# Dummy products of ones on TensorE, in PSUM banks that nobody reads, ahead of four kinds of waits in a decoder trunk

## The edit

A helper `keep_clock` issues n products of ones (weights 128x128, moving operand 128x256, float32) into a PSUM region that nobody reads before it is overwritten; it sets and awaits no semaphore. The helper runs: seven products ahead of the eight sums of x squared in the seven norms of `stage_trunk` (four ahead of an MLP, three ahead of a projection); six after each of those norms, ahead of the MLP or of the next mixer's first projection; six ahead of the output transposes in the last layer; and, in the NSA prompt stage (two layers), four ahead of the first transposes of each group with i == 0 (four groups in a layer). The norm of the first stage gets none. The data path is otherwise the same.

```diff
--- before.py
+++ after.py
@@ -399,8 +399,15 @@
             act.sem_inc(s.m_moved.sem, 4)
             s.m_moved.given += 4
 
-        def rms_pe(pe, squared, summed, bank):
-
+        def keep_clock(pe, out, n):
+
+
+            for _ in range(n):
+                nc.tensor.matmul(out, ones[:, 0:128], ones[:, :], start=True, stop=True)
+
+        def rms_pe(pe, squared, summed, bank, ahead=0):
+
+            keep_clock(pe, PS[:, bank, 0:256], ahead)
             for t in range(DT):
                 pe.wait_ge(squared.sem, squared.at(t + 1))
                 ins = nc.tensor.matmul(PS[:, bank, 0:T], ones[:, 0:128], sq[:, t, :], start=t == 0, stop=t == DT - 1)
@@ -1577,6 +1584,8 @@
                             x = 5 * n + g
                             if x >= 2:
                                 pe.wait_ge(pt_taken.sem, pt_taken.at(x - 1))
+                            if i == 0 and g == 0:
+                                keep_clock(pe, PS[:, 5 + x % 2, 0:256], 4)
                             pe.wait_ge(probs_ready.sem, probs_ready.at(x + 1))
                             if g == 0:
                                 for h in range(GRP):
@@ -3233,10 +3242,12 @@
                 @block.tensor
                 def _(pe):
                     proj_pe(pe)
-                    rms_pe(pe, s0.x_squared, s0.x_summed, 1)
+                    rms_pe(pe, s0.x_squared, s0.x_summed, 1, 7)
+                    keep_clock(pe, PS[:, 2, 0:256], 6)
                     mlp_pe(pe)
                     if mixer:
-                        rms_pe(pe, s1.x_squared, s1.x_summed, 3)
+                        rms_pe(pe, s1.x_squared, s1.x_summed, 3, 7)
+                    keep_clock(pe, PS[:, 2, 0:256] if mixer else PS[:, 3, 0:256], 6)
                     next_pe(pe)
 
                 @block.scalar
```

## The program it belongs to

```python
D_MODEL = 1024; SEQ = 256; DEC_BATCH = 8; DEPTH = 4; D_FF = 4096

def _rmsnorm(x, g):
    y = x32 * lax.rsqrt(jnp.mean(x32 * x32, axis=-1, keepdims=True) + NORM_EPS)
    return (y * g).astype(x.dtype)

for i in range(DEPTH):
    ...
    hp = _rmsnorm(xp, norm_gains[i, 0]) * (1.0 + scp_m) + shp_m      # norm ahead of the mixer
    mp, ... = mixer(hp, ...)                                         # NSA, HGRN2, SSD, NSA
    xp = xp + gtp_m * _rmsnorm(mp, norm_gains[i, 1])
    hp = _rmsnorm(xp, norm_gains[i, 2]) * (1.0 + scp_f) + shp_f      # norm ahead of the MLP
    xp = xp + gtp_f * _rmsnorm(_sq_relu_mlp(hp, w_mlp_in[i], w_mlp_out[i]), norm_gains[i, 3])
    # the same for xs, the sample tokens
```

## Baseline

| | |
|---|---|
| time, median of 3 executions | 2681.06 us (2676.51 to 2683.15) |
| the profiled execution: own time / span | 2678.29 us / 2676.5 us |
| TensorE matmul busy (PE) | 2421.2 us, 90% of the span |
| TensorE weight loads (PEld, overlap PE) | 2052.4 us, 77% |
| VectorE (DVE) / ScalarE (ACT) busy | 1332.2 us, 50% / 734.4 us, 27% |
| DMA queue q1, share of 16 engines' span | 52.4% |
| granted TensorE clock, mean | 0.914 |
| PE waits, L406 on ScalarE's squares L487 | 24.7 us, 7 times, longest 3.5 us |
| PE waits, L1588 on ScalarE L1698 | 20.9 us, 12 times, longest 3.2 us |
| PE waits, L591 on ScalarE's hT L494 | 11.8 us, 4 times, longest 3.0 us |
| PE waits, L1040, L2127, L2580 on VectorE's hT L473 | 2.9 us, once each |
| PE waits, L824 on VectorE's xT L448 | 4.3 us, 3 times, longest 3.1 us |

### One profiled run, no edit

How to read it: one execution, slowest core, us unless ns; L and a number is a source line. 1 busy time by engine, 2 the same in 40 slices (tenths; PEclk the granted TensorE clock), 3 DMA queues, 4 the chain that set the end, 5 groups by cost and what they waited for, 6 DMA issues and landing times. The chain is left out here.

```text
span 2676.5 us, 45105 instructions
## 1 busy us (share of the span) xinstructions
PE 2421.2 (90%) x19008; PEld 2052.4 (77%) x19008; DVE 1332.2 (50%) x2373; ACT 734.4 (27%) x1753; POOL 0.2 (0%) x4
## 2 busy tenths in 40 slices
PE   8959989899999877999999986989999898888998
PEld 6538866589987765899888754789985787647997
DVE  2237464275542472655443276165541773534565
ACT  2114463122011232220132095022011454522200
POOL 0000000000000000000000000000000000000000
PEclk9979978999999987999999966999999996799999
DMA  9898224777643404776433342576657834094441
GB/s 345 283 298 172 69 92 156 256 274 255 228 155 127 125 11 154 255 256 245 170 126 134 90 123 82 189 259 256 242 179 217 179 72 152 17 304 152 158 168 39
DMA packets 287342, 472.69 MB, mean 177 GB/s; under 512 B 14956, under 2 KB 105149, under 8 KB 286662
## 3 DMA queue, kind: packets, MB, share of 16 engines
q1 hardware_dynamic: 272370, 456.04, 52.4%
q10 hardware_dynamic: 14770, 13.76, 1.6%
HBM read 448.72 MB, written 38.04 MB: 182 GB/s over the span
## 5 line engine op out<-in xcount | busy, mean ns | idle before, releaser
L591 PE MATMUL PS<-hT,ring 128*128 128x132 f32 x2048 | 256.4, 282 | 13.9 <-ACT hT L494 11.8
L591 PEld LDWEIGHTS PS<-hT,ring 128*128 128x128 f32 x2048 | 244.4, 194 | 20.3 <-issue 19.7
L591 PE MATMUL PS<-mT,arena 128*128 128x132 f32 x1536 | 186.1, 277 | 0.0
L591 PEld LDWEIGHTS PS<-mT,arena 128*128 128x128 f32 x1536 | 180.0, 191 | 0.0
L2580 PE MATMUL PS<-hT,ring 128*128 128x264 f32 x768 | 174.3, 389 | 2.9 <-DVE hT L473 2.9
L2580 PEld LDWEIGHTS PS<-hT,ring 128*128 128x128 f32 x768 | 146.3, 192 | 28.2 <-issue 3.3
L728 DVE TENSOR_TENSOR arena<-arena,PS 128x264 f32<-128x264 f32 x224 | 89.8, 426 | 134.0 <-PE PS L591 132.8
L1433 DVE COPY arena<-PS 64x512 f32<-64x512 f32 (+1 forms) x160 | 94.2, 589 | 72.2 <-PE PS L1307 71.0
L591 PE MATMUL PS<-arena,ring 128*128 128x132 f32 x1024 | 127.5, 278 | 0.0
L675 ACT ACTIVATE arena<-arena 128x528 f32<-128x528 f32 x64 | 41.1, 643 | 313.4 <-DVE arena L728 313.4
L591 PE MATMUL PS<-mT,ring 128*128 128x132 f32 x1024 | 125.7, 276 | 0.0
(11 more groups left out here) (471 smaller groups left out, 4384.1 us busy)
## 6 DMA issues: line engine op xcount, KB each, us to landing
arena<-in_w_ada SPq DMA_DIRECT2D x36, 2048.0 KB, 12.1
ring<-in_w_mlp_in SPq DMA_DIRECT2D x32, 2048.0 KB, 8.4
ring<-in_w_mlp_out SPq DMA_DIRECT2D x32, 2048.0 KB, 8.6
ring<-in_w_ada SPq DMA_DIRECT2D x12, 2048.0 KB, 14.8
ring<-in_ssd_w_in SPq DMA_DIRECT2D x12, 2048.0 KB, 8.0
ring<-in_nsa_w_in SPq DMA_DIRECT2D x10, 2048.0 KB, 9.4
arena<-in_cache_nsa_kv SPq DMA_DIRECT2D x64, 256.0 KB, 12.4
ring<-in_cache_nsa_kv SPq DMA_DIRECT2D x64, 256.0 KB, 7.7
```

The source lines that it names most:

```text
L591: ins = nc.tensor.matmul(PS[:, bank, at:at + HALF], lhs[:, k, p * 128:(p + 1) * 128], rhs[:, k, :], start=opens and k == 0, stop=closes an ...
```

## A guess before measuring

The prediction took TensorE to bound the kernel. Norm sums 12.6, restarts 8.4, output transposes 0.5 and NSA prompt stage 4 us were summed as 25 us: 2681 - 25 = 2656 us, range 2645 to 2671 us.

## Measured

Change in run time: -1.3%.

The changed kernel takes 2644.34 us (median of 4 executions, 2639.84 to 2649.10) against 2679.07 us for the kernel before: 34.7 us less, a ratio of 0.9871 (95% interval 0.9848 to 0.9893).

What follows compares the result with a forecast made beforehand.

Steps and rivals of the forecast that it cites:

- the NSA term: Added products fit TensorE's 2.25 us wait in the NSA prompt stage; 0.5 us for each of eight groups, 4 us.
- The sums in the norms: Sums of squares in seven norms end earlier at full clock: 1.8 us each, 12.6 us.
- The restarts behind the norms: TensorE's products behind each norm's second wait run faster: 1.2 us for each of seven, 8.4 us.
- The output transposes: Transposes ahead of the output, with added products before them, give about 0.5 us.
- The counter-case: Added products at half clock overrun the seven norms' waits by 3 and 2.8 us: about 2720 us; slower: chance 0.04.

## Looking back

### Why the prediction was wrong: the gain lay where it was put last

The prediction was 2656 us, 25 us less than before, in a range of 2645 to 2671 us. The kernel took 2644.34 us, 34.7 us less than before and just below the range. The direction was right, and so was the mechanism, that work in the waits keeps the clock up; but where that clock pays was misplaced, and two terms were mis-sized, in opposite directions. That the total missed its range by less than 1 us is in part luck, as the two errors of 17.6 and 3.4 us and the 5.3 us given back partly cancel. (The terms add up to 25.5 us, which the prediction wrote as 25.)

**The main cause** of the gain is the granted clock in the two NSA prompt stages. With only their four products per group, and none at the norms, the kernel took 2660.07 us against 2679.01 us: 18.9 us of the gain by the medians, 16.6 us by the ratio of 0.9938. With only the products around the norms it took 2667.80 us, 11.2 us. That it is TensorE's work and not the later order was shown by a kernel in which TensorE just waited at that place: 2683.84 us, 4.8 us slower than before, with the stages' clock at 0.69 to 0.70. With the products the clock of those stages went from 0.71 and 0.72 to 0.88 and 0.86. The Trainium skill's page "TensorE: Matmul & The Clock Gate", section "HAM oscillation — how this bites in real kernels", describes a kernel in which waits between blocks of products let the clock fall, so that each next block starts slow; the traces here agree that work behind a wait runs slow, with score products 0.43 us apart some 4 us behind a wait of 2.25 us, and 0.21 us apart with the added products, though the products right behind that wait still ran at full clock.

**The step that failed: the NSA term.** The prediction took 0.5 us for each of eight groups, 4 us. The traces show the two stages 21.6 us shorter, 2.7 us for each group. It looked at the waiting group alone, and saw that the products fit the 2.25 us. The cost lay later. In the kernel before, the granted clock was 1.00 in the wait and in the 1.6 us behind it, and 0.50 from 2.6 to 7.9 us behind it. In that stretch the same group's last products with the values ran, which cost 1.1 us more than after the change, and the next group's scores, which cost 2.1 us more. VectorE stood idle 5.42 us for these scores before and 2.58 us after. Over the six such waits of the two stages, three in each, its idle time went from 32.8 to 14.4 us, 18.4 of the 21.6 us. The scores at 0.43 us apart had stood in the trace of before, beside 0.11 us for scores of half the columns at a granted clock of 1.00 in the neighbouring group: nearly four times the time for twice the columns is half the clock. It also said that groups alternate between ScalarE and TensorE as the limit. That was right, and should have been followed: where TensorE is the limit in every other group, that group's slow part is time won.

**The sums in the norms were over-sized.** The prediction took 1.8 us for each of seven norms, 12.6 us, and 1.4 us for the last one. The traces show 9.2 us in all: every norm now takes 8.05 or 8.06 us from its first factor to its second, instead of 8.77 to 10.41 us, and the last won 0.9 us. The error is in the floor. The prediction let the sums end one product behind the last square. But ScalarE makes the last four squares faster than TensorE sums them: the third pair of squares starts 2.5 us after the first, and behind it four sums of about 0.45 us each follow in a row. At full clock it is 4.55 us from the start of the sums to the step that reads them, where the prediction had 4.0 us.

**The restarts behind the norms were near.** The prediction took 1.2 us for each of seven, 8.4 us. Six such stretches of the traces, without the one that holds an NSA stage, show 8.4 us, of which single ones won between -0.1 and 2.4 us. The seventh, up to the second NSA prompt stage, took 1.0 us longer (240.78 us before, 241.77 us after). So the total of about 7.4 us is near the term, but that is partly luck: the four stretches that hold an MLP alone won 4.2 us, 1.0 us each, and the other gain stands in stretches that hold a mixer, which also moved by -4.3 and +2.8 us in a kernel without the products behind the norms. How much the six products make stays open: with only the seven ahead of the sums the kernel took 2671.59 us, and with both 2667.80 us, with intervals that touch.

The output transposes, put at 0.5 us, gave 0.2 us from the last norm factor to the end of the span (15.86 us before, 15.68 us after).

**The counter-case came about only in the first group of each NSA prompt stage.** The prediction named added products at half clock that overrun their waits. In the norms they ran at full clock, seven in 3.19 us; in the 7 us of products ahead of the last of these norms the granted clock was 1.00. In the first group of each NSA prompt stage they did run slow, four in 3.6 us at a clock of 0.50, behind 8 us with a clock of 0.71, and held up the first transposes. Yet the work behind them ran at 0.99 for the next 4.5 us, where the same work had 0.50 in the kernel before, and the stage was still 10.6 to 11.0 us shorter.

**Given back.** The part behind the NSA prompt stages (sample attention and output projection, from L1774 to the next norm) took 105.5 and 106.2 us before, and 106.1 and 111.0 us after. It took 109.9 and 110.2 us with the NSA products alone, 108.9 and 108.9 us with the norm products alone, 107.8 and 111.7 us with those ahead of the sums alone, and 105.9 and 110.7 us with the wait alone. It thus moves by up to 5 us in kernels that leave it alone, with one trace for each. Its longer and shorter forms differ in the granted clock: 0.94 in the two of 105.5 and 106.2 us, 0.92 in that of 106.1 us, 0.89 in those of 109.9 to 111.0 us. What lowers it there, and whether the change has a share in it, was not tested.

### What to carry to other kernels

When a wait lets TensorE's clock fall, its price is paid by the work behind the wait, and by whichever engine waits for that work: look at the start-to-start times of products for some microseconds after the gap (here up to 7.9 us), and count the slow part if TensorE is on the path there. Products into an unread bank cost nothing where they end before the data arrive, as the seven ahead of the sums did; where they stand ahead of other work they delay it, here by 0.4 us in a pair of groups. In this kernel they brought most where waits come close together, in a loop that alternates between engines: 32 products there won 18.9 us, 97 elsewhere 11.2 us. Before adding up gains from a faster engine, work out the floor from how its inputs arrive, all of them, not only the last.

### What the hardware showed beyond that

In the kernel before, the same eight sums behind the same wait of 3.53 or 3.54 us took from 5.24 us (at 537.93) to 6.88 us (at 1323.10) in different norms, and the first sixteen records of L591 behind the second wait from 2.30 to 3.86 us. With the waits filled, all seven norms agree within 0.01 us (8.05 and 8.06 us between the two factors). So the waits cost this kernel not only time but also a spread between equal stretches, and one stretch read alone can mislead about the others.

The clock need not be low right behind the wait. In the NSA prompt stage before, TensorE waited from 372.97 to 375.22 with a granted clock of 1.00, worked at 1.00 until 376.80, and only then fell, to 0.59 on average up to 377.80 and 0.50 up to 383.10, although it had worked almost without a gap since the wait. Whoever looks only at the first products behind that wait finds them at full rate.
